# An encoder block on 8 cores: inverse norms moved from GpSimd to ScalarE, indexer scores in one piece, half of the gate after the cap, one weight unsplit

## The edit

- The inverse root of the mean square, and that of the indexer's keys, are computed on ScalarE as an exponential of a logarithm, and no longer on GpSimd as a power.
- The last two low-part matmuls of the key projection go by token block, so that the first half of the blocks is complete earlier; VectorE starts the key norm on four blocks, and splits KG between the halves.
- Both halves of the indexer's logits follow each other on TensorE, with no key projections between them, and use banks 2 to 5 in place of 4 to 7.
- The gate's second half (exponential, logarithm, and the subtraction on VectorE) comes after the scores and their cap; the sums of later blocks on GpSimd follow it.
- The gated query's weights GQ are no longer split: their projection is 8 matmuls in place of 24, on the raw weights.
- Loads, splits, ring slots and evacuations are put in another order (GR0 and GR1 wait for dq_ready in place of gq_ready, WO1 comes behind them, DQ1 has slot 1, WO0's high part is written earlier on ScalarE).

Context is cut.

```diff
--- before.py
+++ after.py
@@ -76,7 +76,7 @@
...
 INDEX = {n: i for i, n in enumerate(CHUNKS)}
-SLOT = {"IQ": 2, "KG": 3, "XN0": 0, "DQ0": 1, "XN1": 2, "DQ1": 0, "GQ": 1, "XN2": 0,
+SLOT = {"IQ": 2, "KG": 3, "XN0": 0, "DQ0": 1, "XN1": 2, "DQ1": 1, "XN2": 0,
@@ -108,7 +108,7 @@
...
     _last[RAW_SLOT[_n]] = _n
-SPLIT = [n for n in CHUNKS if n[:2] != "XT"]
+SPLIT = [n for n in CHUNKS if n in SLOT]
@@ -223,7 +223,6 @@
...
                         for a in (ring_hi, ring_lo))
-        half_neg = sb("half_neg", [P, NB])
@@ -298,14 +297,14 @@
...
             name, value = {"IQ": ("iq_ready", 1), "DQ0": ("dq_half", 1), "DQ1": ("dq_ready", 1),
-                           "GQ": ("gq_ready", 1), "KG": ("kg_ready", NB), "WO0": ("wo_used", 1),
+                           "KG": ("kg_ready", NB), "WO0": ("wo_used", 1),
...
         GLA_T_BANKS, LOGIT_BANKS = (2, 1), (6, 4)
-        Z_BANKS, IDX_BANKS, X1_BANKS, PROB_BANKS = (2, 6), (4, 5, 6, 7), (0, 1, 6, 7), (2, 0, 7)
+        Z_BANKS, IDX_BANKS, X1_BANKS, PROB_BANKS = (2, 6), (2, 3, 4, 5), (0, 1, 6, 7), (2, 0, 7)
@@ -313,7 +312,9 @@
...
-                if n.startswith("XT"):
+                if n == "GQ":
+                    sp.wait_ge(q["gq_ready"], 1)
+                elif n.startswith("XT"):
@@ -351,14 +352,14 @@
...
             load("WO0")
-            load("WO1")
...
-            sp.wait_ge(q["gq_ready"], 1)
+            sp.wait_ge(q["dq_ready"], 1)
...
             load_whole("GR1")
+            load("WO1")
@@ -463,8 +464,12 @@
...
                     m.then_inc(q["sums_used"], 1)
-                ku_low(2 * j, TOKEN_BLOCKS)
-                ku_low(2 * j + 1, TOKEN_BLOCKS)
+                if j < 3:
+                    ku_low(2 * j, TOKEN_BLOCKS)
+                    ku_low(2 * j + 1, TOKEN_BLOCKS)
+            for p in TOKEN_BLOCKS:
+                ku_low(6, (p,))
+                ku_low(7, (p,))
@@ -484,7 +489,7 @@
...
-            pe.wait_ge(q["kd_evac"], 4)
+            pe.wait_ge(q["kd_evac"], 1)
@@ -505,12 +510,11 @@
...
             gla_keys(7, 4, KT)
-            gla_keys(6)
+            gla_keys(6, 0, 4)
...
             m.then_inc(q["iq_t_ready"], 1)
-            gla_keys(5, 0, 4)
@@ -518,24 +522,25 @@
...
                     m.then_inc(q["ik_t_ready"], 1)
-            gla_keys(5, 4, KT)
+            gla_keys(6, 4, KT)
...
                         pe.wait_ge(q["idx_relu"], h + 1)
-                    elif h == 2:
-                        pe.wait_ge(q["g_ready"], 2)
...
+            pe.wait_ge(q["g_ready"], 1)
...
             indexer_logits(0)
+            gla_keys(5, 0, 4)
+            indexer_logits(1)
+            gla_keys(5, 4, KT)
             gla_keys(4)
-            indexer_logits(1)
@@ -592,7 +597,12 @@
...
             gla_keys(0)
-            full_projection("GQ", 3, q["gq_ready"])
+            pe.wait_ge(*raw_landed("GQ"))
+            pe.wait_ge(q["own_t_done"], 1)
+            w_gq = raw_of("GQ").rearrange("p (k n) -> p k n", k=KT)
+            for k in range(KT):
+                m = pe.matmul(ps[:, 3, 0:256], own_t[:, k, :], w_gq[:, k, :], start=(k == 0), stop=(k == KT - 1))
+            m.then_inc(q["gq_ready"], 1)
@@ -858,28 +868,34 @@
...
             own_rstd = rstd[:, OWN:OWN + 1]
+            act.wait_ge(q["mean_ready"], 1)
+            link(act.activation(rstd[:], mean_sq[:], ACT.Ln))
+            act.activation(rstd[:], rstd[:], ACT.Exp, scale=-0.5).then_inc(q["rstd_ready"], 1)
...
+            act.wait_ge(q["u_nat"], 1)
+            for p in (7, 6, 5, 4):
+                dsa_keys(p)
...
             for p in (3, 2, 1):
-                dsa_keys(p)
-            act.wait_ge(q["u_nat"], 1)
-            for p in (7, 6, 5, 4):
...
                      g_nat[:].rearrange("p b (o n) -> p b o n", o=1).to_broadcast([P, NB, 2, GATE_RANK])).then_inc(q["g_hi"], 1)
+            act.wait_ge(q["ku_ready"], NB)
             dsa_keys(0)
-            act.wait_ge(q["ku_ready"], NB)
-            high("XN0")
...
             scaled(iq_n[:], ps[:, 7, 0:256], own_rstd).then_inc(q["iq_nat"], 1)
+            act.wait_ge(q["ik_var"], 1)
+            link(act.activation(ik_stat[:, 2, :], ik_stat[:, 1, :], ACT.Ln))
+            act.activation(ik_stat[:, 2, :], ik_stat[:, 2, :], ACT.Exp, scale=-0.5).then_inc(q["ik_rstd"], 1)
...
                 act.copy(g_s[0:GATE_ROWS, i * HALF:(i + 1) * HALF], ps[0:GATE_ROWS, bank, :]).then_inc(q["g_t_done"], 1)
+            high("XN0")
@@ -917,18 +933,16 @@
...
             link(gate_abs(0))
+            act.wait_ge(q["iq_roped"], 1)
+            act.copy(iq_h[:], iq_d[:, :, 0:IDX_DIM]).then_inc(q["iq_high"], 1)
...
             gate_ln(0)
-            act.wait_ge(q["iq_roped"], 1)
-            act.copy(iq_h[:], iq_d[:, :, 0:IDX_DIM]).then_inc(q["iq_high"], 1)
-            link(gate_abs(1))
...
             act.copy(iq_s[:], ps[:, 5, :]).then_inc(q["iq_t_hi"], 1)
-            link(gate_exp(1))
...
                 act.copy(ik_hi[:, hh * HALF:(hh + 1) * HALF], ps[:, 4 + hh, :]).then_inc(q["ik_t_hi"], 1)
-            gate_ln(1)
+            link(gate_abs(1))
@@ -936,6 +950,8 @@
...
                     gla_keys(7)
+            link(gate_exp(1))
+            gate_ln(1)
@@ -943,37 +959,37 @@
...
             act.wait_ge(q["cum_ready"], 4)
+            gla_keys(6)
...
             act.activation(own_gla[:, 2, :], ps[:, 6, 256:512], ACT.Exp, scale=-1.0 / GLA_TAU).then_inc(q["cum_exp"], 1)
+            weighted_high(6)
...
             act.activation(own_gla[:, 3, :], ps[:, 7, 256:512], ACT.Exp, scale=1.0 / GLA_TAU).then_inc(q["cum_exp"], 1)
-            gla_keys(6)
-            weighted_high(6)
...
             weighted_high(5)
+            high("DQ1")
+            gla_keys(4)
...
             m.then_inc(q["own_t_done"], 1)
-            gla_keys(4)
             weighted_high(4)
-            high("DQ1")
-            high("GQ")
             gla_keys(3)
+            high("XN2")
             weighted_high(3)
+            gla_keys(2)
+            weighted_high(2)
...
             scaled(dq_n[:], ps[:, 2, :], own_rstd).then_inc(q["dq_nat"], 1)
-            high("XN2")
-            gla_keys(2)
-            weighted_high(2)
+            gla_keys(1)
             high("XN3")
+            weighted_high(1)
+            gla_keys(0)
+            high("WO0")
...
             scaled(q_n[:], ps[:, 3, 0:256], q_scale[:]).then_inc(q["gq_nat"], 1)
-            gla_keys(1)
-            weighted_high(1)
-            gla_keys(0)
@@ -981,7 +997,6 @@
...
                        w_pre[:, t:t + 1]).then_inc(q["at_done"], 1)
-            high("WO0")
@@ -1159,12 +1174,9 @@
...
             pool.memset(eps_col[:], EPS).then_inc(q["eps_set"], 1)
-            link(pool.memset(half_neg[:], -0.5))
...
-            pool.wait_ge(q["mean_ready"], 1)
-            pool.tensor_tensor(rstd[:], mean_sq[:], half_neg[:], ALU.pow).then_inc(q["rstd_ready"], 1)
@@ -1172,9 +1184,6 @@
...
                                ALU.subtract).then_inc(q["g_lo"], 1)
-            pool.wait_ge(q["ik_var"], 1)
-            pool.tensor_tensor(ik_stat[:, 2, :], ik_stat[:, 1, :], half_neg[:], ALU.pow).then_inc(q["ik_rstd"], 1)
@@ -1187,22 +1196,14 @@
...
-            pool.wait_ge(q["iq_t_ready"], 1)
-            pool.wait_ge(q["g_ready"], 1)
-            link(pool.tensor_tensor(later[:, 4, :], gate[:, 6, :], gate[:, 5, :], ALU.add))
-            pool.tensor_tensor(later[:, 3, :], later[:, 4, :], gate[:, 4, :], ALU.add).then_inc(q["later_ready"], 1)
-            pool.wait_ge(q["later_ready"], 1)
-            pool.wait_ge(q["g_ready"], 2)
-            link(pool.tensor_tensor(later[:, 2, :], later[:, 3, :], gate[:, 3, :], ALU.add))
-            link(pool.tensor_tensor(later[:, 1, :], later[:, 2, :], gate[:, 2, :], ALU.add))
-            pool.tensor_tensor(later[:, 0, :], later[:, 1, :], gate[:, 1, :], ALU.add).then_inc(q["later_ready"], 1)
...
                 if n == 0:
-                    pool.wait_ge(q["cum_exp"], 5)
+                    pool.wait_ge(q["cum_exp"], 3)
+                if p == 0:
+                    pool.wait_ge(q["cum_exp"], 4)
@@ -1217,6 +1218,14 @@
...
             pool.wait_ge(q["idx_sum"], 2 * IDX_HEADS)
+            pool.wait_ge(q["iq_t_ready"], 1)
+            pool.wait_ge(q["g_ready"], 2)
+            link(pool.tensor_tensor(later[:, 4, :], gate[:, 6, :], gate[:, 5, :], ALU.add))
+            pool.tensor_tensor(later[:, 3, :], later[:, 4, :], gate[:, 4, :], ALU.add).then_inc(q["later_ready"], 1)
+            pool.wait_ge(q["later_ready"], 1)
+            link(pool.tensor_tensor(later[:, 2, :], later[:, 3, :], gate[:, 3, :], ALU.add))
+            link(pool.tensor_tensor(later[:, 1, :], later[:, 2, :], gate[:, 2, :], ALU.add))
+            pool.tensor_tensor(later[:, 0, :], later[:, 1, :], gate[:, 1, :], ALU.add).then_inc(q["later_ready"], 1)
@@ -1224,7 +1233,6 @@
...
             weigh(3)
-            low("GQ")
@@ -1312,14 +1320,13 @@
...
+            low("IQ")
+            dve.wait_ge(q["sums_used"], 1)
```

(16 more changed lines are left out.)

## The program it belongs to

```python
def reference(x, norm_mix_pre, w_in, gla_gate_w2, gla_gate_b, gla_norm_w, idx_k_norm_w, idx_k_norm_b,
              w_out, norm_mix_post, norm_ffn_pre, w_ff1, w_ff2, norm_ffn_post):
    ...
        h = rmsnorm(x, norm_mix_pre[l])
        proj = h @ w_in[l]
        (g_q, g_k, g_v, g_lr, g_r, d_q, d_k, d_v, i_q, i_k, i_w) = jnp.split(proj, offsets, axis=-1)
        g_log = jax.nn.log_sigmoid((g_lr @ gla_gate_w2[l] + gla_gate_b[l]).astype(jnp.float32)) / GLA_TAU
        gla_out = gla_mixer(g_q.reshape(B, S, GLA_HEADS, GLA_DK), g_k.reshape(B, S, GLA_HEADS, GLA_DK), g_v,
                            g_log.reshape(B, S, GLA_HEADS, GLA_DK), g_r, gla_norm_w[l])
    ...
        i_k = rope(layernorm(i_k, idx_k_norm_w[l], idx_k_norm_b[l])[:, :, None, :], pos)[:, :, 0, :]
        i_w = i_w * (IDX_HEADS ** -0.5 * IDX_DIM ** -0.5)
        dsa_out = dsa_mixer(d_q, d_k, d_v, i_q, i_k, i_w)
        mixed = jnp.concatenate([gla_out, dsa_out], axis=-1).astype(x.dtype) @ w_out[l]
        x = x + rmsnorm(mixed, norm_mix_post[l])
        hf = rmsnorm(x, norm_ffn_pre[l]) @ w_ff1[l]
        ff = jnp.square(jax.nn.relu(hf)) @ w_ff2[l]
        x = x + rmsnorm(ff, norm_ffn_post[l])

def dsa_mixer(...):
    ...
        idx_logits = jnp.einsum('bqhd,bsd->bqhs', qib.astype(jnp.float32), kf)
        score = jnp.einsum('bqh,bqhs->bqs', wib.astype(jnp.float32), jax.nn.relu(idx_logits))
        score = jnp.where(allowed[None], score, -jnp.inf)
        _, sel = lax.top_k(score, n_sel)
```

## The kernel as it stood

| | before |
|---|---|
| time, median of 3 runs | 277.93 us (277.45 to 278.73) |
| the profiled execution's own time | 279.43 us |
| its span, slowest core | 277.7 us (cores 272.9 to 277.7) |
| granted TensorE clock, by core | 0.993 to 0.997 |
| TensorE busy | 254.5 us (92%) |
| VectorE busy | 217.6 us (78%) |
| ScalarE busy | 179.9 us (65%) |
| GpSimd busy | 95.8 us (34%) |
| DMA | 61.21 MB, mean 220 GB/s |

### Profiler output for the unedited kernel

How to read it: one execution, slowest core, us unless ns; L and a number is a source line. 1 busy time by engine, 2 the same in 40 slices (tenths; PEclk the granted TensorE clock), 3 DMA queues, 4 the chain that set the end, 5 groups by cost and what they waited for, 6 DMA issues and landing times.

```text
span 277.7 us, 3688 instructions; the slowest of 8 cores (272.9 to 277.7 us)
## 1 busy us (share of the span) xinstructions
PE 254.5 (92%) x1404; PEld 217.0 (78%) x1404; DVE 217.6 (78%) x294; ACT 179.9 (65%) x237; POOL 95.8 (34%) x75
## 2 busy tenths in 40 slices
PE   0599999999999899999999999999999999999981
PEld 0599999979889888764677878888888888888760
DVE  1379968787999999999767579899998779687643
ACT  3699607875664552048777777959888777876711
POOL 0000033885648798989642990000000000000000
PEclk9999999999999999999999999999999999999998
DMA  7999974004044334999810397779999999999102
GB/s 119 353 322 320 334 235 156 1 1 153 0 135 179 143 153 163 309 304 294 309 59 13 151 345 250 221 263 358 302 340 338 352 336 345 349 347 347 41 0 78
DMA packets 10015, 61.21 MB, mean 220 GB/s; under 512 B 1114, under 2 KB 1548, under 8 KB 3468
## 3 DMA queue, kind: packets, MB, share of 16 engines
q1 hardware_dynamic: 9996, 60.97, 65.6%
HBM read 60.44 MB, written 0.52 MB: 220 GB/s over the span
## 4 chain that ended last, share of the span: by engine, by line
PE 49%; DMA 22%; ACT 10%; DVE 8%; POOL 7%; issue 2%; DVEq 0%; SPq 0%; ACTq 0%
DMA raw<-in_F_5a 10%; PE ps L396 9%; PE ps L398 9%; PE ps L397 9%; DMA raw<-in_F_7a 6%; POOL ring_lo L1148 5%; DMA w_gv<-in_GV 4%; PE ps L441 4%; PE ps L443 4%; PE ps L450 4%; DVE more_lo L1283 3%; DMA raw<-in_XT 3%; ACT more_hi L821 3%; PE ps L418 3%; PE ps L545 2%
## 5 line engine op out<-in xcount | busy, mean ns | idle before, releaser
L821 ACT CAST ring_hi<-raw 128x2048 fp32r<-128x2048 f32 x30 | 56.7, 1909 | 10.9 <-DMA raw<-in_F_6b 2.6
L1283 DVE TENSOR_TENSOR ring_lo<-raw,ring_hi 128x2048 fp32r<-128x2048 f32 x21 | 47.7, 2289 | 8.0 <-ACT ring_hi L821 8.0
L1148 POOL TENSOR_TENSOR ring_lo<-raw,ring_hi 128x2048 fp32r<-128x2048 f32 x9 | 41.7, 4637 | 7.4 <-ACT ring_hi L821 6.2
L1413 DVE TENSOR_SCALAR_CACHE_REDUCE junk<-scores,key 128x1024 bf16<-128x1024 f32 x32 | 40.9, 1279 | 1.1
L1283 DVE TENSOR_TENSOR more_lo<-raw,more_hi 128x2048 fp32r<-128x2048 f32 x12 | 27.2, 2289 | 5.3 <-ACT more_hi L821 5.2
L441 PE MATMUL ps<-ring_hi,xt_hi 128*128 128x340 f32 x64 | 21.8, 345 | 10.4 <-ACT xt_hi L829 10.4
L396 PE MATMUL ps<-ring_hi,xt_hi 128*128 128x256 f32 (+1 forms) x88 | 26.5, 301 | 1.0 <-ACT ak L829 1.0
L821 ACT CAST more_hi<-raw 128x2048 fp32r<-128x2048 f32 x12 | 22.7, 1910 | 5.0 <-DMA raw<-in_F_7a 2.3
L398 PE MATMUL ps<-ring_hi,xt_lo 128*128 128x256 f32 (+1 forms) x88 | 25.7, 293 | 0.0
L397 PE MATMUL ps<-ring_lo,xt_hi 128*128 128x256 f32 (+1 forms) x88 | 25.7, 292 | 0.0
L443 PE MATMUL ps<-ring_lo,xt_hi 128*128 128x340 f32 x64 | 21.6, 341 | 0.0
(11 more groups left out here) (281 smaller groups left out, 664.4 us busy)
## 6 DMA issues: line engine op xcount, KB each, us to landing
raw<-in_XN SPq DMA_DIRECT2D x3, 1024.0 KB, 6.2
raw<-in_WO SPq DMA_DIRECT2D x3, 1024.0 KB, 6.1
raw<-in_XT SPq DMA_DIRECT2D x2, 1024.0 KB, 14.3
raw<-in_DQ SPq DMA_DIRECT2D x2, 1024.0 KB, 6.2
w_gr<-in_GR SPq DMA_DIRECT2D x2, 1024.0 KB, 8.6
w_gv<-in_GV SPq DMA_DIRECT2D x2, 1024.0 KB, 13.2
raw<-in_F_0a SPq DMA_DIRECT2D x2, 1024.0 KB, 12.8
raw<-in_F_0b SPq DMA_DIRECT2D x2, 1024.0 KB, 6.2
```

Of the source, the lines that this page charges most:

```text
L821: act.copy(split_of(n)[0], raw_of(n)).then_inc(q["w_hi"], 1)
L1148: pool.tensor_tensor(lo, raw_of(n), hi.bitcast(F32), ALU.subtract).then_inc(q["low_g"], 1)
L1283: dve.tensor_tensor(lo, raw_of(n), hi.bitcast(F32), ALU.subtract).then_inc(q["low_v"], 1)
L1413: link(dve.tensor_scalar(junk[:], scores[:], thr, None, ALU.is_ge, ALU.add, accum_out=count[:]))
```

## A guess before measuring

The weight chain bounds the logits before, the search after. With 1.5 us from a power and 1 us from shorter work, masking starts near 135.8 instead of 140.7: 4.9 us less, 273.2 us, range 270.9 to 276.6.

## Timing with the edit

The edit saved 1.5% of the run time.

The changed kernel takes 274.06 us (median of 6 executions, 273.52 to 275.5); the kernel before, run beside it, 278.37 us (277.45 to 278.73). The ratio is 0.985, with a 95% interval of 0.9825 to 0.9876: 4.3 us faster.

The account below looks back on a forecast made before the run.

Parts of the forecast that it names:

- the weight chain: GpSimd's weight splits, one after another, with TensorE's token sums behind them up to the logits; claimed to end last.
- 3.5 us of slack for the search: VectorE, done with the mask at 137.25 us, idles 3.49 us until the first masked logits at 140.74 us.
- a wait of 11.70 us for the GV weights: Behind TensorE's token sums, from 115.04 us; claimed to be part of the weight chain, with GV no longer queuing afterwards.
- 6 us or more: Gain claimed for the weight chain up to the logits, over its share, so that the search then sets their start.
- GQ's 4.63 us: One GpSimd split, of the gated query's weights, that the weight chain was said to lose.
- the slot's 1.82 us: GpSimd's wait before the split at 91.22 us, said to go since DQ1 no longer needs XN0's slot.
- the loads: The GR loads were said to leave earlier, so GV no longer queues behind them; no size given.
- The search's start: VectorE's threshold search was said to start at about 68.8 us instead of 71.1.
- The powers' end: GpSimd's two powers (3.63, 2.04 us) become logarithms and exponentials; the first makes room for KG's split, the second gives 1.5 us.
- the shorter way through the scores: Ahead of the search, shorter work between the transposes and nothing between the two score halves: a further 1 us.
- GpSimd's sums of later blocks, behind the cap: Feared: suffix adds, some 5 us of GpSimd ahead of DQ0's split, delay cumulative sums and weights; the kernel then takes 279.5 us.
- Everything behind shifts along: All after the logits, up to the last weight loads, follows the output projection and comes 4.9 us earlier.

## Looking back

### Why the prediction was right, and where it was wrong

The prediction was 273.2 us, range 270.9 to 276.6; 274.06 were measured, against 278.37 before. The time and the chain that ended last before came out as said; what would set the stage afterwards did not.

**The main cause.** The kernel is faster because TensorE no longer waits for split weights and weighted keys between the cumulative sums and the logits. On core 7 these waits on GpSimd and ScalarE were 3.5 us before and none after, while a new wait of 0.7 us came in, for the sums of later blocks. The stretch from VectorE's mean square to the first masked logits fell from a mean of 101.6 to 97.8 us, 3.8 of the 4.2 us by which the mean span of the cores fell; 3.0 of these 3.8 us are idle time of TensorE (3.9 to 0.9 us), 0.8 us is busy time that was not traced to a cause. With only the parts that concern the weights in the kernel before (GQ unsplit, the own ring slot of the weight DQ1, ScalarE's and the loads' order), the stretch was 99.0 us; with only the parts that concern the search it was 103.6 us, no gain at all. The last 1.2 us need both: with the weights in order, TensorE waits 1.1 us for `key_lo`, the low half of the keys, which VectorE writes behind the old search, and the earlier search takes that wait away.

**Which chain ends last before.** The prediction said the weight chain (GpSimd's splits and TensorE's sums behind them), with 3.5 us of slack for the search. The chain was right: with only the search parts VectorE was earlier and idled 6.75 us ahead of the masking in place of 2.8 to 3.8. The slack was too large: 3.5 us is the idle time between mask and masked logits on core 0, and 1.1 us of it is there in every run, as TensorE's matmuls on `key_lo` lie between. TensorE came to `key_lo` 2.5 us after it was ready on that core, and 1.8 us after on five others. The prediction also ran this chain through a wait of 11.70 us for the GV weights. That is the time of the transfer; TensorE waited 0.5 us for it on that core, up to 0.7 on two more and not at all on five.

**How much the weight chain wins.** Said: 6 us or more, so that the search would then set the start of the logits. For GpSimd that was right: its split of XN2, the next weight behind GQ, ended at 100.92 in place of 106.84 us on the same core. But TensorE could only lose its own waits, 3.5 us. This is the step that failed: after the change TensorE's own matmuls set the start of the logits, with 96.8 us of work in the 97.8 us and 0.9 us of idle time, and `key_lo` was ready 0.4 to 0.5 us before TensorE came to it on five cores, 2.0 to 2.1 us on three. The prediction never added up TensorE's work as a third chain.

**Why the number came out near.** Forecast were 4.9 us, measured 4.3. Both limits lie close together on five cores, and that is in part luck. The search started earlier than was counted, but the comparison for the ties behind it, 0.75 us long before, took 2.5 us on these five cores, which the forecast didn't have. On the three others it took 0.8 to 0.9 us, and there the mask was written 94.6 to 94.7 us after the mean square, 1.4 us before the 96.1 of the forecast, with no gain in time. The sum itself is 0.2 us off: 277.93 less 4.9 is 273.0.

**What the split is worth.** The prediction counted GQ's 4.63 us as a plain term of the chain. In the new order, 4.6 us more on GpSimd (the split of XN2 done twice) cost 2.0 us. In the old order the missing split gave nothing: the stretch was 101.4 us with GQ unsplit and the loads reordered, for GpSimd then waited 4.10 us for ScalarE. With GQ unsplit and nothing else TensorE waited 2.9 us for the weights GR, as the load of WO1 waited for GQ's raw buffer and held GR up behind it. So the split counts only together with ScalarE's order, the queue's order and the ring slot; of these the prediction counted the slot's 1.82 us and named the loads in passing. What ScalarE's order and the slot give one by one was not measured.

**The search's start.** Forecast 68.8 us in place of 71.1, that is 2.3 us, though the terms named for it add up to 2.5; measured 3.3 (32.3 to 29.1 us behind the mean square). The powers' end and the shorter way through the scores gave more than was counted, but only 1.2 us of it show in the stretch.

**The other side.** The prediction feared that GpSimd's sums of later blocks, behind the cap, hold up the cumulative sums. They do, by 0.7 us of waiting on TensorE, not by all of GpSimd's work on them (4.0 us, where 5 were said): these sums are mostly hidden behind the remaining key projections.

**Everything behind shifts along.** Right: 35.0 us from the first masked logits to the output norm in both kernels, and 98.4 and 98.2 us from there to the end.

### What to carry to other kernels

When a chain of splits seems to set a stage, add up the work of the engine that it feeds as well: the gain goes by that engine's waits (3.5 us here), not by what the chain loses (5.9 us). Taking a split away pays only if those in order behind it can move up: here the load queue, a ring slot and ScalarE's order were changed with it, and GQ unsplit gave nothing with the loads reordered and a new wait of 2.9 us without. A change beside the critical chain can still be needed, as the next limit: the earlier search was worth nothing alone and 1.2 us with the rest. Idle time ahead of a step isn't all slack: 1.1 of the 3.5 us here was work that always lies between.

### What the runs showed that was not expected

- A reused ring slot can hold up everything that stands behind its filling on the same engine. With the weight DQ1 back in the slot that it shares with XN0 and XN2, and all else as in the changed kernel, ScalarE waited 7.92 and 10.41 us, TensorE behind it 9.0 us, and the kernel was 14 us slower than the changed one, with the granted clock at 0.66 for 10 us.
- VectorE and GpSimd slowed each other where both read two tensors from SBUF. GpSimd's sum of two 128x256 tiles took 0.73 to 0.75 us in the changed kernel and 1.56 to 1.59 us while VectorE applied the cap three more times (from start to start 1.65 in place of 0.82 us); VectorE's cap went from 1.23 to 1.52 us (4.57 for three). The next two sums, with VectorE in the search (one tensor), took 0.72 to 0.73 us again. The page "GPSIMD Engine Reference" of the Trainium skill (section 8, Key points) says that GpSimd shares its SBUF interfaces with VectorE, with contention for VectorE instructions with two SBUF inputs; the trace agrees.
- VectorE's comparison for the ties (128x1024, L1435) took 0.88 us on core 7 and 2.46 us on core 0 of the same execution of the changed kernel, there beside GpSimd's last products and memsets. That is the 1.6 us by which the mask comes later on five of the cores; what exactly delays it was not isolated. Core 0:

```profile
121.84 2.46 DVE L1435 TENSOR_SCALAR ties<-scores,key 128x1024 f32<-128x1024 f32 x1
```

- A split of the same 128x2048 tile takes 4.6 us on GpSimd and 2.29 us on VectorE in these traces. The same page (section 4.1, Engine selection) calls GpSimd about two times slower for elementwise work with two inputs; the trace agrees.
